# Forty up tiles ahead of the first down product, held partly in the weight ring, with the down tiles in dead arena space and the gates stored by reading round

## Chip, core and metric

The kernel runs on one core of a Trainium2 chip. The metric is the device time of one execution in microseconds (us); the change is judged by the median of several runs. In a profile the engines are PE (TensorE matmul), PEld (its weight loads), DVE (VectorE), ACT (ScalarE), POOL (GpSimd) and SP (SyncE, which here only issues DMAs).

## What is computed

One step of a hybrid decoder layer in float32 for 512 prompt tokens and 8 sample tokens: differential attention beside a Mamba-2 scan, a memory cross-attention, and a PEER feed-forward. The change touches only the last part:

```
q  = (t @ wq).reshape(T, 8, 2, 64)                # 8 heads, two halves
s  = einsum('thcd,chkd->thck', q, keys)           # 128 keys per half
sv, si = top_k(s, 16)
fs, fi = top_k(sv[..., 0, :, None] + sv[..., 1, None, :], 16)
eid = si0 * 128 + si1  (of the 16 chosen pairs)   # one of 16384 experts
act = gelu(einsum('td,thkd->thk', t, u_tab[eid]))
y   = einsum('thk,thkd->td', softmax(fs) * act, v_tab[eid])
```

## The kernel before

The feed-forward treats its tokens in two ways, side by side.

**Rows.** 272 of the 520 tokens (two blocks of 128, and 16 more) fetch their chosen experts: POOL gathers one expert row for each of 128 tokens (a tile `gs` of 128 x 2048, 1.05 MB, by an indirect DMA), DVE multiplies it (a dot product with `u_tab` rows at L2234, a scaled sum of `v_tab` rows at L2246). There are 544 such gathered tiles, called rows here. Four buffers hold them; POOL issues a gather when DVE has finished the row four before. `rows_by(st)` says how many rows DVE must have done after step `st` of the loop below: each step has a weight (`weight_of`), 1, or 0.5 in the first 8 and in some of the last steps, and 0 in the last 4.

**Dense.** The other 248 tokens go through all 16384 experts. An expert has a high index i and a low index n, 128 of each. PE makes 128 *up tiles* (`up_pe`, L2298: 16 matmuls into `pst`), one for each i; ACT applies Gelu (`up_act`, L2307) and writes the tile to `wt`; DVE multiplies it by gates (`gate_dve`, L2316, L2321); eight up tiles make a *round*, and from a round PE makes 16 *down products* (`down_pe`, L2331: 8 matmuls into `pj`), which DVE adds to `xb` (`down_dve`, L2340). Up tiles are loaded by SP into `ring[:, 0:2]` (1 MB each, two slots), down tiles into `ring[:, 2:4]` (0.5 MB each, four slots, `value_tile`). A load is issued when its slot is free: up tile j when up tile j-2 has been used, down tile n when n-4 has.

**Gates.** A gate is the softmax weight of an expert for a token, and zero for most. PE makes them from one-hot rows: for chunk q of four tokens (62 chunks, `NQ`) DVE writes the "highs" (L2386) and ACT the "lows" (L2402, L2405; for some chunks DVE at L2381), each in three buffers of `hots`; PE multiplies them (`gates_pe`, L2417), ACT copies the result to a staging tile (`gates_act`, L2433), and after four chunks stores it to DRAM from its own queue (L2436; the last two chunks L2439). Chunks 0 to 27 need the keys that DVE selects head by head (`later_keys`) and then a pick (`pick_dve`); chunks 28 to 61 need a second pick. PE turns the picked indices round in `flat_pe` (L2346).

**Order.** All orders are written out by hand. `experts_pe` first makes `EARLY` = 24 up tiles, with the gate chunks between them where `chunks(j)` puts them; this stretch is called the gate stage here. Then come 128 steps `st`: in steps 8 to 111 one up tile (number st + 16), and in every step down products 2st and 2st+1. The first down product needs round 0 gated, and that needs all gates stored and then loaded again (`gate_load`: 15 pieces of 512 bytes for each partition, and a second small DMA of 256-byte pieces). DVE and SP have loops of the same steps. SP's queue is strictly in order.

Of the kernel before, what the change touches and what calls it, by code (L numbers as in the profile page):

```python
# [20 lines left out]
P = 128  # L21
# [115 lines left out]
def decoder_step(nc, a):  # L137
    ctx = ExitStack()
    with ctx:
# [1788 lines left out]
        wt, at = carve(0, SLOTS * EG, TD)  # L1928
        hots, at = carve(at, 5, 4 * P)
        assert at <= SAMPLES, at  # L1930
        later, at = carve(SAMPLES, PH, 2 * PK)
# [4 lines left out]
        near8, at = carve(at, 2, PK)  # L1936
# [16 lines left out]
        pick8, at = carve(at, 3, P)  # L1953
        adot, at = carve(at, P)
        wexp, at = carve(at, P)
        sel, at = carve(at, 4, P)
        flat, at = carve(at, 3, TD)
        gts, at = carve(at, 2, EG * TS)
# [5 lines left out]
        spare, at = carve(at, 4 * P)  # L1964
        assert at <= ARENA, at
        lows = (hots[:, 0, :], hots[:, 1, :], hots[:, 2, :])
        highs = (hots[:, 3, :], hots[:, 4, :], spare)
        one8 = one[0:8 * TS, 0:TOPK, :]
        gate = (mixf[:, 0:D], mixf[:, D:2 * D])
        gd = dram("gates", (NBATCH, P, D))  # L1970
        gd8 = dram("gates8", (P, P * TS))
# [17 lines left out]
        def value_tile(n):  # L1989

            return ring[:, 2 + n % 4 // 2, n % 2 * EG * P:(n % 2 + 1) * EG * P]
# [24 lines left out]
        s_low = sem("s_low")  # L2016
        s_xadd = s_stn
# [243 lines left out]
        def rows_pool(pool):  # L2261
            for s in range(ROWS):
                b, n = s // (2 * P), s % P if s < 4 * P else s % XT
                up = s % (2 * P) < (P if s < 4 * P else XT)
                if n == 0 and up:
                    pool.wait_ge(*((s_eid, 1), (s_eid, 2), (s_p8, 16 * PH + 32 * XG))[b])
# [35 lines left out]
        def up_act(act, j):  # L2302
# [4 lines left out]
            act.activation(wt[:, j % EARLY, :], pst[:, j % 2, 0:TD], ACT.Gelu).then_inc(s_gl, 1)  # L2307

        def gate_dve(dve, j):
# [3 lines left out]
            if k == 0:  # L2313
                dve.wait_ge(s_gt[r % 2], 32 * (r // 2 + 1))
            w = wt[:, j % EARLY, 0:GD].rearrange("p (b t) -> p b t", t=16)
            dve.tensor_tensor(w, w, gate[r % 2][:, 0:NBATCH * P].rearrange("p (b n) -> p b n", n=P)[:, :, k * 16:(k + 1) * 16],  # L2316
                              ALU.mult).then_inc(s_w, 1)
            if k == EG - 1:
                s = r % SLOTS * EG
                w = wt[:, s:s + EG, GD:TD]  # L2320
                dve.tensor_tensor(w, w, gts[:, r % 2, :].rearrange("p (j t) -> p j t", t=TS), ALU.mult).then_inc(s_w, 1)  # L2321

        def down_pe(pe, n):
# [6 lines left out]
            for k in range(EG):  # L2330
                m = pe.matmul(sums(n), value_tile(n)[:, k * P:(k + 1) * P], wt[:, r % SLOTS * EG + k, :],  # L2331
# [39 lines left out]
        def highs_dve(dve, q):  # L2371

            if q == 0:
                dve.wait_ge(s_hout, 16)
# [14 lines left out]
        def lows_act(act, q):  # L2389

            if q == 0:
                act.wait_ge(s_hout, 16)
# [28 lines left out]
        def gates_act(act, q):  # L2421
# [558 lines left out]
```

## Time and profile before

| | |
|---|---|
| median of 3 runs | 3527.83 us (3520.11 to 3530.85) |
| span of the profiled execution | 3524.7 us |
| PE, DVE, POOL, ACT busy, share of the span | 92%, 63%, 29%, 15% |
| granted TensorE clock, mean | 0.959 of full speed |
| bytes moved by DMA | 1131.91 MB, 321 GB/s over the span |

The profiled execution's own time is its span, 3524.7 us; the median of the runs stands 3.1 us above it. Shares of busy time are averages over stages with different limits, so the stages are read one by one.

### The profile page before, as it was taken

The page shows a single profiled execution, that of the slowest core. Times are in us where ns is not written, and L with a number is a line of the kernel's source. Part 1 is how long each engine was busy: PE and PEld are TensorE (multiplying, and loading weights), DVE is VectorE, ACT ScalarE, POOL GpSimd, SP SyncE. Part 2 cuts the span into 40 slices and gives each one's busy share as a digit, 9 for nine tenths or more (in the row PEclk, how much of TensorE's full clock was granted, in tenths as well). Part 3 has the DMA queues.
Part 4 walks back from the last instruction along what each step waited for, and adds up shares of the span by engine and source line. Part 5 has one row for each costly group of instructions (what it writes and reads, how often), then busy time and mean ns, then how long its engine had stood idle before and what let it go on. Part 6 is the DMA issues. An engine that isn't in the chain of part 4 may idle for free.

```text
span 3524.7 us, 41022 instructions
## 1 busy us (share of the span) xinstructions
PE 3247.4 (92%) x15778; PEld 2804.6 (80%) x15778; DVE 2218.1 (63%) x3796; ACT 542.5 (15%) x1301; POOL 1024.3 (29%) x688
## 2 busy tenths in 40 slices
PE   8989889998998987669976999999999999999999
PEld 6866668877777766457866888999999989999998
DVE  2234654177885976689987985655556565655654
ACT  2221210202231310212665000000000000000000
POOL 0102210001331333421322242444444244444431
PEclk9999999999998999799987999999999999999999
DMA  4538774437895989775889899999999999999996
GB/s 180 195 102 313 277 289 155 160 137 275 349 406 210 399 351 413 285 301 195 341 311 331 305 384 412 388 391 403 394 401 388 382 407 406 390 396 392 388 386 260
DMA packets 226259, 1131.91 MB, mean 321 GB/s; under 512 B 25106, under 2 KB 68338, under 8 KB 115202
## 3 DMA queue, kind: packets, MB, share of 16 engines
q0 software_dynamic: 93776, 631.45, 45.6%
q1 hardware_dynamic: 129938, 481.57, 35.8%
q10 hardware_dynamic: 2352, 16.27, 1.2%
q8 instruction: 126, 2.06, 0.2%
q14 instruction: 67, 0.55, 0.0%
HBM read 1093.54 MB, written 35.64 MB: 320 GB/s over the span
## 4 chain that ended last, share of the span: by engine, by line
PE 68%; DVE 14%; DMA 9%; issue 3%; ACT 3%; SPq 2%; POOL 1%; POOLq 0%; DVEq 0%; ACTq 0%; another core or an unknown queue 0%
PE pj L2331 22%; PE pj L342 21%; PE pst L2298 19%; DVE wide L2246 3%; DMA gs<-in_peer_u,arena 3%; DVE gs L2234 2%; SPq L2463 1%; DMA ring<-in_w 1%; DMA out_ssm_s<-arena 1%; DMA ring<-in_up 1%; PE pj L1899 1%; DVE arena L2386 1%; ACT mix L2433 1%; POOL gs L2284 1%; DMA arena<-gates 1%
## 5 line engine op out<-in xcount | busy, mean ns | idle before, releaser
L2331 PE MATMUL pj<-arena,ring 128*128 128x248 f32 x4096 | 883.3, 375 | 29.9 <-DVE arena L2321 17.4
L2298 PE MATMUL pst<-hb,ring 128*128 128x248 f32 x4096 | 885.2, 375 | 14.2 <-DMA ring<-in_up 10.4
L2331 PEld LDWEIGHTS pj<-arena,ring 128*128 128x128 f32 x4096 | 783.7, 191 | 112.3 <-DVE arena L2321 17.8
L2298 PEld LDWEIGHTS pst<-hb,ring 128*128 128x128 f32 x4096 | 782.4, 192 | 95.2 <-DMA ring<-in_up 11.5
L2284 POOL DMA_INDIRECT gs<-in_peer_v,arena x272 | 481.7, 1771 | 877.2 <-DVE wide L2246 792.3
L2284 POOL DMA_INDIRECT gs<-in_peer_u,arena x272 | 461.4, 1696 | 872.5 <-DVE arena L2234 681.1
L2246 DVE SCALAR_TENSOR_TENSOR wide<-gs,arena,wide 128x2048 f32<-128x2048 f32 x271 | 636.7, 2349 | 71.5 <-DMA gs<-in_peer_v,arena 57.6
L2234 DVE CUSTOM_DVE_ANT_0 gs<-gs,wide 128x2048 f32<-128x2048 f32 x272 | 623.2, 2291 | 60.5 <-DMA gs<-in_peer_u,arena 43.7
L342 PE MATMUL pj<-hb,ring 128*128 128x256 f32 x2048 | 474.7, 386 | 4.4 <-DVE hb L276 3.2
L342 PEld LDWEIGHTS pj<-hb,ring 128*128 128x128 f32 x2048 | 390.2, 193 | 65.7 <-issue 10.6
L2340 DVE TENSOR_TENSOR xb<-pj,xb 128x248 f32<-128x248 f32 x256 | 104.6, 415 | 531.1 <-PE pj L2331 531.1
L342 PE MATMUL pj<-gs,ring 128*128 128x264 f32 x1792 | 426.7, 392 | 2.0 <-DVE gs L276 2.0
L342 PEld LDWEIGHTS pj<-gs,ring 128*128 128x128 f32 x1792 | 338.6, 192 | 72.1 <-issue 15.7
L2307 ACT ACTIVATE arena<-pst 128x248 f32<-128x248 f32 x128 | 48.3, 377 | 1536.1 <-PE pst L2298 1536.1
L342 PE MATMUL pj<-mix,ring 128*128 128x264 f32 (+1 forms) x1024 | 231.8, 390 | 15.5 <-DMA ring<-in_w 15.5
L342 PEld LDWEIGHTS pj<-mix,ring 128*128 128x128 f32 x1024 | 198.4, 194 | 48.3 <-DMA ring<-in_w 16.3
L596 DVE SCALAR_TENSOR_TENSOR arena<-arena,par 128x264 f32<-128x264 f32 (+1 forms) x32 | 15.7, 489 | 106.1 <-ACT arena L536 105.6
L2386 DVE TENSOR_SCALAR arena<-con,arena 128x128 f32<-128x128 f32 x248 | 69.6, 354 | 12.7 <-PE ptr L2417 5.4
L1899 PE MATMUL pj<-mix,ring 128*128 128x264 f32 (+1 forms) x256 | 61.4, 396 | 16.9 <-DVEq L305 15.9
L1899 PEld LDWEIGHTS pj<-mix,ring 128*128 128x128 f32 x256 | 49.1, 196 | 29.5 <-issue 20.9
L2402 ACT ACTIVATE arena<-con,arena 128x128 f32<-128x128 f32 x216 | 67.7, 387 | 3.0 <-ACT mix L2433 2.8
L624 POOL DMA_DIRECT2D out_k_a<-arena x8 | 4.5, 566 | 185.2 <-DVE arena L596 185.2
(394 smaller groups left out, 2116.3 us busy)
## 6 DMA issues: line engine op xcount, KB each, us to landing
ring<-in_w SPq DMA_DIRECT2D x160, 1024.0 KB, 6.7
ring<-in_up SPq DMA_DIRECT2D x128, 1024.0 KB, 9.0
ring<-in_down SPq DMA_DIRECT2D x256, 512.0 KB, 9.1
gates<-mix ACTq DMA_DIRECT2D x15, 1024.0 KB, 6.6
mix<-gates SPq DMA_DIRECT2D x16, 960.0 KB, 13.9
xb<-in_cache_k POOLq DMA_DIRECT2D x16, 512.0 KB, 6.3
wide<-in_cache_k POOLq DMA_DIRECT2D x16, 512.0 KB, 5.5
xb<-in_cache_v POOLq DMA_DIRECT2D x16, 512.0 KB, 10.4
```

The source lines that it names most:

```text
L342: m = pe.matmul(bank(cols, gi, stage, i, j), ring[:, tile % RING, c * P:(c + 1) * P], src[:, c, 0:cols], start=(c == 0), stop=(c == DC - 1))
L1899: m = pe.matmul(bank(cols, gi, "wo", n, 0), ring[:, tile % RING, k * P:(k + 1) * P], mix[:, c, 0:cols], start=(c == 0), stop=(c == XH - 1))
L2234: dve.tensor_tensor_reduce(out=row(s), in0=row(s), in1=hnat[:, :], scale=1.0, scalar=0.0, op0=ALU.mult, op1=ALU.add, accum_out=adot[:, n:n ...
L2246: dve.scalar_tensor_tensor(out=acc[:, :], in0=row(s), scalar=wexp[:, n:n + 1], in1=acc[:, :], op0=ALU.mult, op1=ALU.add).then_inc(s_used, 1)
L2284: pool.indirect_dma_start(out=row(s), out_offset=None, in_=a["peer_u"] if up else a["peer_v"], in_offset=bass.IndirectOffsetOnAxis(ap=whic ...
L2298: m = pe.matmul(pst[:, j % 2, 0:TD], ring[:, j % 2, c * P:(c + 1) * P], hb[:, c, XT:TA], start=(c == 0), stop=(c == DC - 1))
L2307: act.activation(wt[:, j % EARLY, :], pst[:, j % 2, 0:TD], ACT.Gelu).then_inc(s_gl, 1)
L2331: m = pe.matmul(sums(n), value_tile(n)[:, k * P:(k + 1) * P], wt[:, r % SLOTS * EG + k, :], start=(k == 0), stop=(k == EG - 1))
L2340: dve.tensor_tensor(xb[:, c, XT:TA], sums(n), xb[:, c, XT:TA], ALU.add).then_inc(s_ev, 1)
L2386: dve.tensor_scalar(highs[q % 3][:, i * P:(i + 1) * P], co("iota"), flat[:, 0, t:t + 1], flat[:, 2, t:t + 1], ALU.is_equal, ALU.mult).then ...
L2402: act.activation(low[:, i * P:(i + 1) * P], co("iota"), ACT.Abs, bias=flat[:, 1, t:t + 1], scale=-1.0).then_inc(s_low, 1)
L2433: act.activation(stage, src, ACT.Copy).then_inc(s_gev, 1)
```

## The change

It does six things. (1) `SLOTS` goes from 3 to 5 rounds, so that 40 up tiles, not 24, come ahead of step 0, and in the loop the up tile of a step is st + 32; the loop's last 32 steps, not 16, have no up tile, and weigh 0.5 for the rows. (2) Rounds 3 and 4 of each five lie in `ring[:, 2:4]` (`wt2`, `slot`). (3) Down tiles move to the arena: three slots where the one-hot rows lie, which are dead when the last gate chunk is done, and one over small tiles that are dead by then; the first four loads wait for that. (4) The gate chunks are spread over up tiles 4 to 21 and 23 to 36 instead of 4 to 17 and 19 to 21. (5) The gates lie in DRAM by reading round: a store now writes 16 pieces of 512 bytes for each partition (256 bytes in the last one), and a round's gates are one load of 7936 contiguous bytes for each partition. (6) The 16 small DMAs of `extra_choices` move from behind the first gate loads to behind the load of up tile 8.

```diff
-        NU, SLOTS, EARLY, STEPS = EG * EN, 3, 3 * EG, EG * EN
+        NU, SLOTS, HOME, STEPS = EG * EN, 5, 3, EG * EN
+        EARLY = SLOTS * EG
-        GATED = EARLY - EG
+        AHEAD, GATED = EARLY - EG, 2 * EG
...
-        wt, at = carve(0, SLOTS * EG, TD)
-        hots, at = carve(at, 5, 4 * P)
+        wt, at = carve(0, HOME * EG, TD)
+        wt2, _ = carve(0, (SLOTS - HOME) * EG, TD, of=ring[:, 2:4, :].rearrange("p a b -> p (a b)"))
+        HOTS = at
+        hots, at = carve(at, 6, 4 * P)
...
-            return ring[:, 2 + n % 4 // 2, n % 2 * EG * P:(n % 2 + 1) * EG * P]
+            at0 = SPENT if n % 4 == 3 else HOTS + n % 4 * EG * P
+            return arena[:, at0:at0 + EG * P]
+
+        def slot(r):
+
+            s = r % SLOTS
+            return wt[:, s * EG:(s + 1) * EG, :] if s < HOME else wt2[:, (s - HOME) * EG:(s - HOME + 1) * EG, :]
...
-            return 0.5 if st < EG or st >= STEPS - 2 * EG else 1.0
+            return 0.5 if st < EG or st >= STEPS - AHEAD else 1.0
...
-                act.dma_start(gd[n], gate[n % 2]).then_inc(s_gw[n % 2], 16)
+                act.dma_start(gd[:, :, n * P:(n + 1) * P].rearrange("r p c -> p r c"),
+                              gate[n % 2].rearrange("p (r c) -> p r c", c=P)).then_inc(s_gw[n % 2], 16)
...
             if n < 4:
-                sp.wait_ge(s_tile, LAST[N_TILES - 2 + n // 2])
+                sp.wait_ge(s_gm, NQ)
...
-            sp.dma_start(gate[r % 2][:, 0:NBATCH * P].rearrange("p (b n) -> p b n", n=P),
-                         gd[:, :, r * P:(r + 1) * P].rearrange("b p n -> p b n")).then_inc(s_gt[r % 2], 16)
-            sp.dma_start(gts[:, r % 2, :], gd8[:, r * EG * TS:(r + 1) * EG * TS]).then_inc(s_gt[r % 2], 16)
+            sp.dma_start(gate[r % 2][:, 0:GW], gd[r]).then_inc(s_gt[r % 2], 16)
...
-            for n in range(4):
-                down_load(sp, n)
             sp.wait_ge(s_turnc, 10)
             sp.dma_start(far[3, 0:XT], gate[1][0:XT, :]).then_inc(s_spill, 16)
             for j in range(2, EARLY):
+                if j == EARLY - 1:
+                    for n in range(4):
+                        down_load(sp, n)
                 up_load(sp, j)
+                if j == EG:
+                    extra_choices(sp)
...
-        FLAT = {2: 0, 18: 1}
+        FLAT = {2: 0, 22: 1}
+        LAST_GATES = EARLY - 4
...
-                if k < 18:
-                    return NQ_HALF * max(k - 3, 0) // 14
-                return NQ_HALF + (NQ - NQ_HALF) * min(k - 18, 3) // 3
+                if k < 22:
+                    return NQ_HALF * min(max(k - 3, 0), 18) // 18
+                return NQ_HALF + (NQ - NQ_HALF) * min(k - 22, LAST_GATES - 22) // (LAST_GATES - 22)
...
-                if EG <= st < STEPS - GATED:
-                    up_pe(pe, st + GATED)
+                if EG <= st < STEPS - AHEAD:
+                    up_pe(pe, st + AHEAD)
```

PE, in the second half of the gate stage. `pst<-hb,ring` is one up tile, `ptr` and `pov` are the two banks that take the gate chunks in turn. Before, from up tile 18 on:

```order
L2298 MATMUL pst<-hb,ring 128x248 x16
L2346 MATMUL pov<-con,arena 128x128 x3
L2352 MATMUL pov<-con,arena 128x8 x3
L2298 MATMUL pst<-hb,ring 128x248 x16
L2417 MATMUL ptr<-arena 128x128 x4
L2417 MATMUL pov<-arena 128x128 x4
L2417 MATMUL ptr<-arena 128x128 x4
L2417 MATMUL pov<-arena 128x128 x4
L2417 MATMUL ptr<-arena 128x128 x4
L2417 MATMUL pov<-arena 128x128 x4
```

With the change, from up tile 22 on:

```order
L2307 MATMUL pst<-hb,ring 128x248 x16
L2354 MATMUL pov<-con,arena 128x128 x3
L2360 MATMUL pov<-con,arena 128x8 x3
L2307 MATMUL pst<-hb,ring 128x248 x16
L2425 MATMUL ptr<-arena 128x128 x4
L2425 MATMUL pov<-arena 128x128 x4
L2307 MATMUL pst<-hb,ring 128x248 x16
L2425 MATMUL ptr<-arena 128x128 x4
L2425 MATMUL pov<-arena 128x128 x4
L2307 MATMUL pst<-hb,ring 128x248 x16
L2425 MATMUL ptr<-arena 128x128 x4
L2425 MATMUL pov<-arena 128x128 x4
```

The 34 chunks that stood behind three up tiles, 11 or 12 in a row, now stand two or three at a time behind fourteen.

SP, from the loads of the gate stage to the first ones of the loop. `in_up` and `in_down` are the up and down tiles, `mix<-gates` and `arena<-gates` the two DMAs of a gate load. Before:

```order
L2446 DMA ring<-in_up 128x2048 x22
L2461 DMA mix<-gates 128x15x128
L2463 DMA arena<-gates 128x64
L2461 DMA mix<-gates 128x15x128
L2463 DMA arena<-gates 128x64
L2468 DMA arena<-far 128x2048
L2446 DMA ring<-in_up 128x2048 x2
```

With the change:

```order
L2456 DMA ring<-in_up 128x2048 x30
L2463 DMA arena<-in_down 128x1024 x4
L2456 DMA ring<-in_up 128x2048
L2471 DMA mix<-gates 128x1984 x2
L2476 DMA arena<-far 128x2048
L2456 DMA ring<-in_up 128x2048 x2
L2463 DMA arena<-in_down 128x1024 x6
```

A gate load is one DMA instead of two, the first four down loads stand behind the load of up tile 38 (before, they stood ahead of up tile 2's), and the 16 small DMAs that followed the last of the rows of before are gone from there.

## Rows read from the trace of the kernel before

**Rows 1.** Busy us by engine (PE, PEld, DVE, ACT, POOL), clock, DMA share, GB/s.

```profile
1625.00:1800.00 175.00, 158.36 (x833) 144.03 (x832) 168.16 (x428) 89.47 (x195) 50.76 (x25) 0.95 0.78 303
1800.00:1930.00 130.00, 87.10 (x439) 78.86 (x439) 98.60 (x180) 81.30 (x172) 26.03 (x23) 0.76 0.85 305
1930.00:2062.00 132.00, 119.50 (x545) 106.56 (x545) 122.14 (x314) 4.76 (x8) 38.16 (x20) 0.95 0.86 316
2062.00:2180.00 118.00, 115.85 (x544) 104.52 (x544) 79.53 (x68) 3.02 (x8) 41.13 (x32) 0.98 1.02 413
2400.00:2600.00 200.00, 200.00 (x958) 181.68 (x957) 117.35 (x135) 5.66 (x15) 89.06 (x44) 1.00 1.00 395
```

**Rows 2.** Waits of PE from 1450 us on: us in total, times, longest.

```profile
PE pj L2331 <- DVE arena L2321: 17.4, 1, 17.4
PE pj L2331 <- DVE xb L2340: 12.5, 4, 6.0
PE pst L2298 <- DMA ring<-in_up: 10.4, 3, 7.7
```

**Rows 3.** PE's timeline: start, us, what, records, idle before and its releaser.

```profile
1650.07 14.89 PE L2298 MATMUL pst<-hb,ring 128*128 128x248 f32 x64
...
1681.75 1.05 PE L2417 MATMUL ptr<-arena 128*128 128x128 f32 x8
1682.64 1.06 PE L2417 MATMUL pov<-arena 128*128 128x128 f32 x8
...
1801.51 0.90 PE L2346 MATMUL pov<-con,arena 128*128 128x128 f32 x3 [7.85 <-DVEq L2194]
...
1929.98 5.33 PE L2331 MATMUL pj<-arena,ring 128*128 128x248 f32 x12 [17.41 <-DVE arena L2321]
...
3401.85 100.56 PE L2331 MATMUL pj<-arena,ring 128*128 128x248 f32 x480
```

**Rows 4.** DVE's timeline in the gate stage: highs of a head, three rows, start of the second pick.

```profile
1672.39 4.19 DVE L2386 TENSOR_SCALAR arena<-con,arena 128x128 f32<-128x128 f32 x16
...
1693.06 7.25 DVE L2246 SCALAR_TENSOR_TENSOR wide<-gs,arena,wide 128x2048 f32<-128x2048 f32 x3
...
1786.41 0.29 DVE L2175 TENSOR_TENSOR arena<-arena 128x128 f32<-128x128 f32 x1
```

**Rows 5.** ACT's timeline: the lows of one chunk, then the copy of another.

```profile
1850.28 1.24 ACT L2402 ACTIVATE arena<-con,arena 128x128 f32<-128x128 f32 x4
...
1852.09 1.06 ACT L2433 ACTIVATE mix<-ptr 128x512 f32<-128x512 f32 x1
```

**Rows 6.** The chain that ended last, in order of time, up to the first down product.

```profile
1898.36 2.07 ACT mix L2433 x2
...
1900.46 7.10 DMA gates<-mix
...
1908.05 19.01 DMA arena<-gates
...
1927.15 2.64 DVE arena L2316 x8
```

**Rows 7.** SP's own timeline: a small DMA, and a gate load in the loop.

```profile
1927.98 0.57 SPq L2489 DMA_DIRECT2D arena<-arena  x1
...
2151.95 18.22 SPq L2463 DMA_DIRECT2D arena<-gates  x1
```

**Rows 8.** DMA issues of the whole execution: KB each, median us to landing.

```profile
mix<-gates SPq DMA_DIRECT2D x16, 960.0 KB, 13.9
```

**Rows 9.** DMA issues of the stretch 1624 to 1800 us, same columns.

```profile
ring<-in_up SPq DMA_DIRECT2D x19, 1024.0 KB, 8.2
```

**Rows 10.** DMA issues of the stretch 3400 to 3500 us, same columns.

```profile
ring<-in_down SPq DMA_DIRECT2D x29, 512.0 KB, 5.8
```

**Rows 11.** All DMAs that touch the tensor gates, from issue to landing.

```profile
DMA to landing us min/median/max: 3.9/14.2/30.1
```

**Rows 12.** One 20 us stretch, columns as in the first group.

```profile
2120.00:2140.00 20.00, 20.00 (x97) 18.18 (x96) 13.01 (x12) 0.38 (x1) 4.68 (x5) 1.00 1.01 418
```

More of the change, by code:

```diff
@@ L1927, in decoder_step @@
         assert HEADS >= CROSS_B and at <= HSAVE, at
-        wt, at = carve(0, SLOTS * EG, TD)
-        hots, at = carve(at, 5, 4 * P)
-        assert at <= SAMPLES, at
-        later, at = carve(SAMPLES, PH, 2 * PK)
+        wt, at = carve(0, HOME * EG, TD)
+        wt2, _ = carve(0, (SLOTS - HOME) * EG, TD, of=ring[:, 2:4, :].rearrange("p a b -> p (a b)"))
+        HOTS = at
+        hots, at = carve(at, 6, 4 * P)
+        later, at = carve(at, PH, 2 * PK)
         near, _ = carve(at, 2, PK)
@@ L1956, in decoder_step @@
         sel, at = carve(at, 4, P)
+        SPENT = at
+        near8, at = carve(at, 2, PK)
+        pick8, at = carve(at, 3, P)
         flat, at = carve(at, 3, TD)
-        gts, at = carve(at, 2, EG * TS)
+        assert at >= SPENT + EG * P
         eid = arena[:, at:at + 3 * P].bitcast(I32).rearrange("p (a b) -> p a b", b=P)
@@ L1963, in decoder_step @@
         xsum, at = carve(at, XT)
-        spare, at = carve(at, 4 * P)
         assert at <= ARENA, at
         lows = (hots[:, 0, :], hots[:, 1, :], hots[:, 2, :])
-        highs = (hots[:, 3, :], hots[:, 4, :], spare)
+        highs = (hots[:, 3, :], hots[:, 4, :], hots[:, 5, :])
         one8 = one[0:8 * TS, 0:TOPK, :]
         gate = (mixf[:, 0:D], mixf[:, D:2 * D])
-        gd = dram("gates", (NBATCH, P, D))
-        gd8 = dram("gates8", (P, P * TS))
+        GW = NBATCH * P + EG * TS
+        gd = dram("gates", (EN, P, GW))
         far = dram("far", (4, P, D))
@@ L2016, in decoder_step @@
         s_low = sem("s_low")
+        s_xch = sem("s_xch")
         s_xadd = s_stn
@@ L2306, in up_act @@
                 act.wait_ge(s_v, (j // EG - SLOTS + 1) * EN)
-            act.activation(wt[:, j % EARLY, :], pst[:, j % 2, 0:TD], ACT.Gelu).then_inc(s_gl, 1)
+            act.activation(slot(j // EG)[:, j % EG, :], pst[:, j % 2, 0:TD], ACT.Gelu).then_inc(s_gl, 1)
         def gate_dve(dve, j):
@@ L2313, in gate_dve @@
             if k == 0:
-                dve.wait_ge(s_gt[r % 2], 32 * (r // 2 + 1))
-            w = wt[:, j % EARLY, 0:GD].rearrange("p (b t) -> p b t", t=16)
+                dve.wait_ge(s_gt[r % 2], 16 * (r // 2 + 1))
+            w = slot(r)[:, k, 0:GD].rearrange("p (b t) -> p b t", t=16)
             dve.tensor_tensor(w, w, gate[r % 2][:, 0:NBATCH * P].rearrange("p (b n) -> p b n", n=P)[:, :, k * 16:(k + 1) * 16],
@@ L2318, in gate_dve @@
             if k == EG - 1:
-                s = r % SLOTS * EG
-                w = wt[:, s:s + EG, GD:TD]
-                dve.tensor_tensor(w, w, gts[:, r % 2, :].rearrange("p (j t) -> p j t", t=TS), ALU.mult).then_inc(s_w, 1)
+                w = slot(r)[:, :, GD:TD]
+                dve.tensor_tensor(w, w, gate[r % 2][:, NBATCH * P:GW].rearrange("p (j t) -> p j t", t=TS), ALU.mult).then_inc(s_w, 1)
         def down_pe(pe, n):
@@ L2330, in down_pe @@
             for k in range(EG):
-                m = pe.matmul(sums(n), value_tile(n)[:, k * P:(k + 1) * P], wt[:, r % SLOTS * EG + k, :],
+                m = pe.matmul(sums(n), value_tile(n)[:, k * P:(k + 1) * P], slot(r)[:, k, :],
                               start=(k == 0), stop=(k == EG - 1))
@@ L2518, in experts_sp @@
             up_load(sp, EARLY + 1)
-            extra_choices(sp)
             for st in range(-2, STEPS):
-                if st - EG >= 0 and st + 2 + 2 * EG < NU:
-                    up_load(sp, st + 2 + 2 * EG)
+                if st - EG >= 0 and st + 2 + AHEAD < NU:
+                    up_load(sp, st + 2 + AHEAD)
                 for n in (2 * st + 4, 2 * st + 5):
@@ L2576, in experts_act @@
             for st in range(STEPS):
-                if EG <= st < STEPS - GATED:
-                    up_act(act, st + GATED)
+                if EG <= st < STEPS - AHEAD:
+                    up_act(act, st + AHEAD)
                 if st == LATE + PH:
```

22 lines of the change are left out of this document (10 added, 12 removed).

## Prediction

> **What bounds the kernel now.** I read the table of stretches first [rows 1]. From about 2062 us on PE is the bound: in 2400 to 2600 it is busy for all of the 200 us, at full clock. DMA is nearly full there too, 395 GB/s at a share of 1.00. Ahead of that PE is not full: in 1800 to 1930 it is busy 87 of 130 us at 0.76 of its clock, and that busy time is stretched by the clock. Then the waits of PE [rows 2]: the longest, 17.4 us, is that of the first down product for its gated round; DVE's sums into `xb` cost 12.5 us, late up tiles 10.4. The chain to the first down product [rows 6] says what the 17.4 us is: after the last copy of gates a store of 7.1 us, the load of the gates of 19.0, eight multiplications on DVE of 2.6. Last, PE's timeline [rows 3]: 480 records of down products take 100.56 us, so 32 records, which are two down products or one up tile, take 6.70 us. A gate chunk takes 0.89 us (from 1681.75 to 1682.64).
>
> So the first down product starts at T1 = 1930.0, and the rest to the span's end takes 3524.7 - 1930.0 = 1594.7 us. Its tiles are 128 pairs of down products and 104 up tiles, 232 x 6.70 = 1554.4. The remaining 40.3 us are waits [rows 2], cold tiles behind them, the extra sums and the last output.
>
> **The change, part by part.**
>
> *The loop.* It has 88 up tiles, not 104: 216 x 6.70 = 1447.2 us. That is 107.2 us taken out of a stretch that PE bounds. What they cost is how much later T1 comes.
>
> *Gate stage, first half.* Up to the end of up tile 2 nothing that PE waits for changes, so up tile 3 starts at 1650.1 as before [rows 3]. Then come up tiles 3 to 21 with 28 chunks, 19 x 6.70 + 28 x 0.89 = 152.2 us, to 1802.3. DVE is no longer ahead of PE. It has three buffers, so it can write the highs of chunk 27 only when chunk 24 is multiplied, which on PE stands behind up tile 20: 1650.1 + 18 x 6.70 + 25 x 0.89 = 1793. Then come one chunk of highs (1.1 us, a quarter of 4.19), three rows (7.25) [rows 4], and the second pick, 15.1 us (from 1786.41 [rows 4] to PE's transposes at 1801.51 [rows 3]). The transposes come at 1793 + 23.5 = 1816.5, 15 us later than before. PE, free at 1809, waits 7.5 us, as it waited 7.85 before.
>
> *Second half.* From 1818, fourteen up tiles, 93.8 us, and 34 chunks, 30.3. Of three chunks in a row the third waits for lows that ACT makes only behind the up tile's Gelu, 1.8 us, and for a copy of 1.06 [rows 5], against the 1.8 us that two chunks take on PE: about 1.2 us each, in six groups less those with shared lows, 6 us. A first up tile at half clock adds 2. The last chunk is done at about 1950. Before, the 34 chunks were paced by ACT and DVE, with PE waiting between them; now PE's up tiles fill that time.
>
> *From the last gate to T1.* 1.5 us of copies as the chain shows [rows 6], then the last two stores. They now write short pieces; the trace shows only loads of such pieces, 13.9 us median [rows 8], against 7.1 for the store of long ones. Between these bounds I take the upper, since the piece is the same: landed at 1965.5. The gate load now has long rows, like an up tile: 8.2 us at the load of this stage [rows 9] instead of 19.0. With 2.8 us on DVE, T1 = 1976.5. PE has up tiles 37 to 39 until 1972, so by the lower bound (7.1) T1 would be 1972 all the same. The four down loads, issued as the last chunk ends, have over 20 us and need 5.8 each [rows 10].
>
> One rule of the Trainium skill prices the pieces lower ("DMA: Bandwidth & Descriptors", section "Why small descriptors are slow (HBM only)"): some three fabric cycles for each descriptor beside its 32-byte beats, for 512 bytes 19 cycles for 16. An estimate by it is 7.1 x 19/16 = 8.4 us for the store; T1 would again be PE's 1972, and the time 4 us lower. The measured 13.9 beside 8.2 is a factor of 1.7, so the trace does not agree with it.
>
> *Sixteen small DMAs* at 0.57 us [rows 7] and the step between them: 10 us on SP behind the load of up tile 8. The load of up tile 9 is issued 3 us late; it has 9.4 us of cover (one tile, three chunks) for 8.2, so PE may wait 2 us, once. The same 10 us go from SP's queue at 1928.
>
> *Steps 0 to 10* stay bound by DVE, busy 122 of 132 us [rows 1], mostly with the later head selections, which are not touched. The weights now sum to 106, not 114, so 333 rows stand at 3.14 a full step, not 2.92: one row more by step 10, 2.4 us.
>
> *The loop's gate loads.* Before, the second DMA of each could block SP (18.22 us at 2152 [rows 7]), and the up tile behind it came 7.7 us late [rows 2]. With one DMA of long rows this goes: -8 us with the cold tile behind. This is bounded by zero and by the 10.4 us of all late up tiles.
>
> *DMA in the loop.* A full step moves 1.05 MB up, 1.05 MB down, 3.14 rows of 1.05 MB and an eighth of a gate load of 1.02 MB: 5.52 MB in 13.4 us, 412 GB/s. By the same count before had 5.28 MB, 394 GB/s, and the table shows 395, so the count is good. What can DMA give? 413 GB/s over 118 us and 418 in a stretch inside it, with PE at 20.00 of 20 [rows 1, 12]. So it fits, by 1%. I charge 6 us of scattered waits, between nothing and rival two. In the last 32 steps the pace is 2.70 MB in 6.70 us, 402 GB/s.
>
> *Sum.* T1 1976.5 + 1447.2 + (40.3 + 2.4 - 8 + 6) = 3464.4 us of span; with the 3.1 us by which the median stands above the profiled span, 3467.5. I say 3466.
>
> **The rivals.**
>
> *One, more free than that.* If the gate stage took the extra up tiles with no delay of T1 beyond its 17.4 us wait, T1 would be near 1940 and the time 3430. For it: PE is idle or cold for much of 1800 to 1930. Against it: 134 us of tiles and chunks cannot fit in the 98 us that the second half took. Chance 0.05; 3430 to 3445.
>
> *Two, DMA becomes the bound of the loop.* The loop's steps 8 to 123 move 88 x 5.52 + 28 x 2.70 + 2 = 563 MB. At 413 GB/s that is 1363 us, under PE's 88 x 13.4 + 28 x 6.70 = 1367. At 395, the rate that the loop held, it is 1425, +58: 3524, no change; halfway, at 404, +27: 3493. For it: the share is 1.00 at 395 already, with three gathers queued. Against it: DMA moved 413 to 418 when more was asked [rows 1, 12], and 395 is just what PE's pace asks. Chance 0.14: 0.09 below the bound of a measurable gain, 0.05 at it.
> The Trainium skill would make it worse ("HBM Reference", section "Specifications (TRN2)"): about 358 GB/s effective for a core when both of a pair are running. At 358 the 563 MB take 1573 us, an estimate of +206. This core runs alone and held 395 to 418, so here the trace decides against 358.
>
> *Three, up loads bound the gate stage.* With two slots, a load has one up tile and the chunks on both sides of it, 9.4 us in the first half (10.3 before) and 11 in the second. It needs 8.2 [rows 9], and now competes with stores of short pieces. If landing took half as long again, 12.3, a tile would take (12.3 + 6.7)/2 = 9.5 us, not 8.1, for 33 tiles: +46, 3512. For it: no spare slot. Against it: PE shows no such wait at 8.5 us a tile. Chance 0.10, from 3485 to 3515, nearly all of it a gain.
>
> *Four, slower: the stores hold up the gates.* Two staging tiles, so the copies of batch n wait for store n-2, and stores follow one another in one queue. A batch of four chunks takes 15.6 us in the second half. If a store took S, the second half would take 8.5 S; at S = 23 that is 64 us more and the gain is gone; at 30.1, the longest of any DMA of gates [rows 11], the second half grows by 124 and the first, seven batches, by 58: 3648. For it: writes of short pieces are not in the trace, and those of the last store are half as long again. Against it: the median of reads is 13.9, and that under a fuller load. Chance 0.08 slower, 0.03 for something milder, near 3500.
>
> *That the up tiles do not move.* PE's order is fixed and shows 40 ahead of the first down product, so this cannot be.
>
> **How the numbers follow.** The forecast, 3450 to 3485, has 0.60; rival one 0.05; two 0.14; three 0.10; four 0.11. The predicted time is the forecast's. The range must leave out no more than 2 in 10: from 3440 (leaving 0.03 of rival one) to 3512 (leaving four's 0.08, two's 0.05 and 0.02 of three). About 0.3%, 10.6 us, can be told from no change. Faster by more: 0.60 + 0.05 + 0.09 + 0.09 + 0.03 = 0.86; within it: 0.05 + 0.01 = 0.06; slower: 0.08.
>
> **What the profile will show.** First down product at 1965 to 1990 (before 1930). The second transposes at 1816; their wait 7 us again. Stores of gates at 12 to 15 us, gate loads under 10 instead of 13.9, and no SP row over 5 us beside them. In the loop 13.4 us a step at 410 to 415 GB/s with PE full; in the last 32 steps 6.7 us. Wrong would make it: PE waiting for `in_up` or `in_down` in many steps of the loop (rival two), for `in_up` ahead of T1 (three), or ACT waiting for its stores (four).

## The result

The changed kernel took 3499.2 us (median of 4 runs, 3495.7 to 3499.6) beside 3528.3 us for the kernel before: a ratio of 0.992, 95% interval 0.9902 to 0.9938. It is faster, by 29 us and not by the 62 that the prediction gave; 3499 lies in the range of 3440 to 3512, but outside the forecast of 3450 to 3485. The profiled execution of the changed kernel spans 3497.4 us, 33.0 more than the predicted sum of 3464.4.

PE's timeline of the changed kernel: start, us, what, records, idle before and its releaser. The rows answer to [rows 3].

```profile
1653.38 14.86 PE L2307 MATMUL pst<-hb,ring 128*128 128x248 f32 x64
...
1705.10 9.68 PE L2307 MATMUL pst<-hb,ring 128*128 128x248 f32 x32 [3.84 <-DMA ring<-in_up]
...
1829.37 0.90 PE L2354 MATMUL pov<-con,arena 128*128 128x128 f32 x3 [7.28 <-DVEq L2203]
...
1964.62 13.55 PE L2307 MATMUL pst<-hb,ring 128*128 128x248 f32 x64
1989.92 8.93 PE L2307 MATMUL pst<-hb,ring 128*128 128x248 f32 x32 [11.75 <-DMA ring<-in_up]
2003.25 27.05 PE L2339 MATMUL pj<-arena 128*128 128x248 f32 x120 [4.40 <-DVE arena L2329]
```

The rows stand for: up tiles 3 and 4, up tile 9 (late, and slower behind its wait), the second transposes (PE turning round the second pick, with which the second half begins), up tiles 37 and 38 behind the last chunk, up tile 39, and the first down product. T1 is 2003.25, where 1976.5 was predicted. The chain that ended last, in order of time, as in [rows 6]:

```profile
1963.54 0.37 ACTq L2444
...
1964.01 2.05 ACT mix L2441 x2
1966.08 29.53 DMA gates<-mix
1995.68 4.65 DMA mix<-gates
...
2000.42 2.50 DVE arena L2325 x8
```

The last store of gates, half a megabyte in 256-byte pieces, landed 29.5 us behind its issue; the gate load behind it took 4.65 us, where the load of [rows 6] took 19.0. The store ahead of it in the same queue, the last of 1 MB, was issued at 1963.5 and took 30.6 us. Behind it, the last store also held up the engine that issued it. Its one row (shortest, median and longest in ns, time of the first and last):

```profile
L2448 ACTq DMA_DIRECT2D gates<-mix x1: 22112/22112/22112, 1966.1 to 1966.1; - x1
```

Past T1 the kernel does what the sum counted on. The stretch 2180 to 3200 (busy us of PE, PEld, DVE, ACT, POOL; clock, DMA share, GB/s), as in [rows 1]:

```profile
2180.00:3200.00 1020.00, 1020.00 (x4878) 926.86 (x4877) 630.24 (x607) 29.23 (x78) 230.76 (x249) 1.00 1.02 416
```

PE is busy for all of it. Waits of PE, as in [rows 2], the three that bear on this:

```profile
PE pj L2339 <- DVE xb L2348: 17.4, 4, 10.9
PE pst L2307 <- DMA ring<-in_up: 16.9, 3, 11.8
...
PE pj L2339 <- DMA arena<-in_down: 9.0, 5, 4.4
```

The long wait for the gated round has become 4.4 us, but up tile 39 is late by 11.75 us just ahead of it and ends at 1998.85. So two things were late together: had the gates alone been in time, T1 would have come at most 4.4 us sooner.

Counted from the start of the expert stage (the first up tile, 1624.34 before and 1626.36 after), T1 came at 305.6 us before, was predicted at 352.2 and came at 376.9. The rest behind T1 took 1594.7 before, was predicted at 1487.9 and took 1494.2. So 24.7 of the 33.0 us are in the gate stage, 6.3 behind T1, and 2.0 ahead of the stage.

### The profile page after: what moved, and what is told of

The parts are those of the page before. It is cut to its first block, busy times and chain, and to the rows that moved or that the text cites. A ratio compares the mean times of both kernels' runs of the same rounds, so it can differ in the third digit from the quotient of the medians.

```text
span 3497.4 us, 40989 instructions
## 1 busy us (share of the span) xinstructions
PE 3238.8 (93%) x15778; PEld 2795.6 (80%) x15778; DVE 2211.0 (63%) x3796; ACT 544.4 (16%) x1301; POOL 768.4 (22%) x688
## 4 chain that ended last, share of the span: by engine, by line
PE 71%; DVE 12%; DMA 10%; issue 3%; ACT 2%; POOL 1%; SPq 1%; POOLq 0%; DVEq 0%; another core or an unknown queue 0%; ACTq 0%
PE pst L2307 22%; PE pj L2339 22%; PE pj L342 20%; DMA gs<-in_peer_u,arena 3%; DVE wide L2255 2%; DVE gs L2243 2%; DMA ring<-in_w 1%; DMA arena<-in_down 1%; DMA out_ssm_s<-arena 1%; DMA gates<-mix 1%; PE pj L1899 1%; DMA xb<-in_cache_v 1%; POOL gs L2293 1%; PE pov L2425 1%; DMA arena<-in_state_ssm 1%
## 5 line engine op out<-in xcount | busy, mean ns | idle before, releaser
L2307 PEld LDWEIGHTS pst<-hb,ring 128*128 128x128 f32 x4096 | 783.4, 192 | 101.4 <-DMA ring<-in_up 17.9
L2293 POOL DMA_INDIRECT gs<-in_peer_v,arena x272 | 363.6, 1337 | 1018.0 <-DVE wide L2255 949.8
L2339 PE MATMUL pj<-arena 128*128 128x248 f32 x2560 | 556.2, 377 | 26.5 <-DVE xb L2348 17.4
L2339 PEld LDWEIGHTS pj<-arena 128*128 128x128 f32 x2560 | 492.3, 193 | 80.9 <-issue 18.8
L2293 POOL DMA_INDIRECT gs<-in_peer_u,arena x272 | 323.5, 1189 | 990.9 <-DVE arena L2243 812.2
L2339 PE MATMUL pj<-ring,arena 128*128 128x248 f32 x1536 | 329.7, 374 | 4.8 <-DMA arena<-in_down 4.6
L2339 PEld LDWEIGHTS pj<-ring,arena 128*128 128x128 f32 x1536 | 292.5, 191 | 36.5 <-DMA arena<-in_down 6.9
L342 PE MATMUL pj<-mix,ring 128*128 128x264 f32 (+1 forms) x1024 | 232.1, 390 | 15.6 <-DMA ring<-in_w 15.6
L342 PEld LDWEIGHTS pj<-mix,ring 128*128 128x128 f32 x1024 | 198.6, 194 | 48.4 <-DMA ring<-in_w 16.4
L2316 ACT ACTIVATE arena<-pst 128x248 f32<-128x248 f32 x80 | 30.2, 377 | 893.8 <-PE pst L2307 893.8
L2348 DVE TENSOR_TENSOR xb<-pj,xb 128x248 f32<-128x248 f32 x256 | 97.0, 410 | 101.2 <-PE pj L2339 101.2
L2316 ACT ACTIVATE ring<-pst 128x248 f32<-128x248 f32 x48 | 18.0, 377 | 490.0 <-PE pst L2307 467.8
## 6 DMA issues: line engine op xcount, KB each, us to landing
mix<-gates SPq DMA_DIRECT2D x16, 992.0 KB, 15.3
```

Source lines behind the costliest of these rows:

```text
L342: m = pe.matmul(bank(cols, gi, stage, i, j), ring[:, tile % RING, c * P:(c + 1) * P], src[:, c, 0:cols], start=(c == 0), stop=(c == DC - 1))
L2293: pool.indirect_dma_start(out=row(s), out_offset=None, in_=a["peer_u"] if up else a["peer_v"], in_offset=bass.IndirectOffsetOnAxis(ap=whic ...
L2307: m = pe.matmul(pst[:, j % 2, 0:TD], ring[:, j % 2, c * P:(c + 1) * P], hb[:, c, XT:TA], start=(c == 0), stop=(c == DC - 1))
L2316: act.activation(slot(j // EG)[:, j % EG, :], pst[:, j % 2, 0:TD], ACT.Gelu).then_inc(s_gl, 1)
L2348: dve.tensor_tensor(xb[:, c, XT:TA], sums(n), xb[:, c, XT:TA], ALU.add).then_inc(s_ev, 1)
```

## The experiments

Twelve runs, each the changed kernel with the edit that is shown (`...` stands for further lines) or named. The second transposes and T1 are counted from the stage's start, since that start lies anywhere from 1620.1 to 1628.9 in these profiles; "rest" is the span behind T1.

| | second transposes behind start | last store to land | T1 behind start | rest | time |
|---|---|---|---|---|---|
| before | 177.2 | 7.1 | 305.6 | 1594.7 | 3528 |
| changed | 203.0 | 29.5 | 376.9 | 1494.2 | 3499.2 |
| e1 small store from SP | 201.6 | 22.7 | 377.6 | 1492.9 | 3492.2 |
| e2 down loads behind the gates | 198.7 | 24.5 | 368.6 | 1501.0 | 3495.2 |
| e3 small DMAs in pairs | 196.2 | 29.6 | 370.1 | 1494.3 | 3495.1 |
| e4 samples' gates first | 201.9 | 27.9 | 374.0 | 1492.6 | 3493.7 |
| e5 rows read ahead | 201.8 | 14.2 | 360.6 | 1492.5 | 3476.5 |
| e6 last gates earlier | 205.8 | 28.7 | 386.1 | 1491.7 | 3503.9 |
| e7 gates by token | 203.4 | 14.4 | 376.1 | 1511.7 | 3517.6 |
| e8 24 up tiles ahead | 177.3 | 31.5 | 315.8 | 1581.4 | 3526.4 |
| e9 rows read behind | 201.7 | 44.2 | 390.3 | 1495.9 | 3514.6 |
| e10 as e5, timed | 200.4 | 14.0 | 360.1 | 1493.6 | 3481.9 |
| e11 three edits | 198.0 | 14.6 | 362.4 | 1494.9 | 3480.3 |
| e12 rows off the pick | 195.3 | 14.2 | 355.0 | 1492.3 | 3470.4 |

The times of e1 to e9 are single executions, and e10 shows what that is worth: its four lie between 3477.3 and 3485.4. The times of e10 to e12 are medians of 4, 4 and 5, beside the parts of one profiled execution. Where the first half is the same, the second transposes still scatter from 198.7 to 205.8.

### Why is the last store slow? Three experiments

**e1.** The small store is issued by SP.

```diff
-                act.dma_start(gd[:, :, NBATCH * P:GW]...).then_inc(s_gw[n % 2], 16)
...
                 if j == EARLY - 1:
+                    sp.wait_ge(s_gev, NQ)
+                    sp.dma_start(gd[:, :, NBATCH * P:GW]...).then_inc(s_gw[NBATCH % 2], 16)
                     for n in range(4):
```

> Only the last store of gates, of 256-byte pieces, is moved from ACT's queue to SP's, ahead of the first four down loads. In the changed kernel it blocks ACT for 22.1 us and lands after 29.5, and the first down product starts at T1 = 2003.3. Theory A (it stands behind the 2048 pieces of the store before it on ACT's queue): it lands in 10 to 13 us, no row of ACT over 5 us is left there, and T1 is 1985 to 1990. Theory B (pieces of 256 bytes are slow by themselves): 25 to 30 us again, T1 2000 to 2005, and SP is blocked instead of ACT. Theory C (DMA is full of gathers, down loads and up tile 39 just then): 15 to 20 us, as it is now ahead of the down loads, and the down loads come late instead, T1 about 1995.

It took 22.7 us, between what theories B and C gave. SP's timeline (start, us, what) shows where the block went:

```profile
1958.39 0.38 SPq L2518 DMA_DIRECT2D gates<-mix  x1
1958.82 18.97 SPq L2461 DMA_DIRECT2D arena<-in_down  x4
1977.83 0.49 SPq L2454 DMA_DIRECT2D ring<-in_up  x1
```

Here the DMA behind a store of 2048 pieces waits on SP's queue, as it did on ACT's: the first of the four down loads took 16.7 us to issue. Up tile 39 was now issued at 1977.8, PE waited 18.2 us for it, and that tile alone set T1, which stayed where it was. Theory A, that the store of the other kind ahead of it is the cause, is out.

**e2.** The first four down loads are issued behind the first two gate loads.

```diff
-                if j == EARLY - 1:
-                    for n in range(4):
-                        down_load(sp, n)
                 up_load(sp, j)
...
             gate_load(sp, 1)
+            for n in range(4):
+                down_load(sp, n)
```

> The first four down loads are issued behind the loads of the gates of the first two rounds, and no longer ahead of up tile 39. Theory C (the last small store lands late because four down loads, gathers and up tile 39 fill DMA): it lands in 12 to 18 us instead of 29.5, up tile 39 in 10 instead of 18.4, and T1 is near 1990, if the down loads, 6 us each, do not become the last to come. Theories A (queue of ACT) and B (short pieces): 26 to 30 us as before, T1 2003 to 2010.

24.5 us: 5 less, not the 12 or more of theory C. T1 came 8.3 us sooner. The rest behind T1 grew by 7 us, nearly all in the last steps of the loop, where down tiles came late ten times (11.5 us) and not five; why, no run shows.

**e4.** The two chunks of the samples' gates are made first in the second half (`place(q)` gives each chunk its batch and part).

```diff
-            n = q // 4
+            m, n, part = place(q)
...
-            if q == NQ - 1:
+            if n == NBATCH and part == 1:
```

> The two chunks of the samples' gates are made first in the second half, not last, so that the store of 256-byte pieces goes out some 130 us earlier and the last store is one of 512-byte pieces, the only one behind the last gates. Theories A (queue) and B (short pieces): it lands in 9 to 15 us as the others did (9.1 median), T1 1982 to 1988. Theory C (contention of that moment): 20 to 28 us for this one too, T1 1994 to 2002. By B the small store, early, still takes 20 us or more; by A it takes 12 or less if the store before it has landed.

The small store, alone at 1841, landed in 4.4 us, and the last store, now of 512-byte pieces, in 27.9:

```profile
L2461 ACTq DMA_DIRECT2D gates<-mix x1: 367/367/367, 1841.0 to 1841.0; - x1
...
DMA to landing us min/median/max: 4.4/4.4/4.4
```

```profile
1963.76 27.94 DMA gates<-mix
```

So pieces of 256 bytes are not slow by themselves: theory B is out, and what counts is the moment. The DMA queues of the changed kernel in two stretches of 6 us (packets, MB, share of the 16 engines) show what the moment is. First 1978 to 1984, then 1990 to 1996; q10 is ACT's queue with the stores, q0 POOL's with the gathers, q1 SP's with the weights.

```profile
q0 software_dynamic: 220, 1.63, 64.2%
q1 hardware_dynamic: 213, 0.80, 32.6%
q10 hardware_dynamic: 221, 0.11, 6.2%
```

```profile
q10 hardware_dynamic: 3325, 1.16, 74.2%
q0 software_dynamic: 28, 0.10, 4.0%
```

While gathers run, the stores move as many packets as they do, 221 for 220, and SP's queue 213; but the stores' packets are of 500 bytes and the gathers' of 7.4 KB. When the gathers stop, 3325 pieces go in 6 us. With the down loads away (e2, 1970 to 1976) it is the same, 238 for 236, though SP's queue moved only 98:

```profile
q0 software_dynamic: 236, 1.73, 68.2%
q1 hardware_dynamic: 98, 0.67, 26.5%
q10 hardware_dynamic: 238, 0.12, 6.7%
```

This is theory D: the gathers' queue and the stores' queue take turns, one packet each, so that a store of short pieces is done only when the gathers are. The gathers stop only when DVE, having read its six rows (`R_LAST`) behind the last highs, waits for the gates, and so for the store itself.

The Trainium skill says as much ("DMA: Bandwidth & Descriptors", section "Queues, rings and completion order"): each DMA engine goes round its queues packet by packet. The page puts a packet at some 9 to 17 descriptors. The trace agrees on the turns between these two queues, 221 for 220, and not on the size: a turn moved 500 bytes of the store, one piece.

### Theory D, tried from both sides

**e5.** DVE's six rows are read earlier, one more in six places of the second half.

```diff
-                    rows_dve(dve, o, R_GATE)
-            rows_dve(dve, o, R_LAST)
+                    rows_dve(dve, o, R_GATE + (q in (29, 33, 37, 41, 45, 49)))
```

> Theory D, formed on the runs so far: the DMA queues take turns packet by packet, so a store of 256- or 512-byte pieces moves one piece for each 8 KB packet of a gather or a weight load, and stands nearly still until the gathers stop (in the changed kernel 172 to 224 pieces in each 6 us from 1966 to 1990, then 3325 in the next 6 when the gathers have stopped). Here the six rows that DVE reads behind its last highs are read earlier, one more in six of the seventeen places of the second half, and nothing else: the gathers have stopped when the last two stores go out, and only the first down loads and up tile 39 stand against them. Theory D: the last store lands in 12 to 16 us instead of 29.5, and T1 is 13 to 18 us earlier counted from the stage's start (376.9 in the changed kernel), 359 to 364. If it is plain bandwidth or the order in the queue, gathers matter little: 26 to 30 us, T1 374 to 378 behind the stage's start.

14.2 us, T1 360.6: as theory D had it. The chain, then PE's timeline:

```profile
1960.24 14.17 DMA gates<-mix
1974.47 4.87 DMA mix<-gates
```

```profile
1972.60 6.96 PE L2307 MATMUL pst<-hb,ring 128*128 128x248 f32 x32 [0.25 <-DMA ring<-in_up]
1982.27 33.73 PE L2339 MATMUL pj<-arena 128*128 128x248 f32 x160 [2.71 <-DVE arena L2329]
```

Up tile 39 is no longer late either, and ACT was held for 0.96 us, not 22.1, to issue the last store. Against SP's queue alone the stores do better than one for one: 1634 packets for 287 from 1960 to 1966.

```profile
q10 hardware_dynamic: 1634, 0.82, 55.0%
q1 hardware_dynamic: 287, 1.07, 44.8%
```

**e9.** The reverse: six more rows behind the last highs.

```diff
-                    rows_dve(dve, o, R_GATE)
-            rows_dve(dve, o, R_LAST)
+                    rows_dve(dve, o, R_GATE * (q not in (29, 33, 37, 41, 45, 49)))
+            rows_dve(dve, o, R_LAST + 6)
```

> The reverse of the run with the rows read ahead: six rows of the second half are moved behind DVE's last highs, so that twelve and not six follow there. Theory D (a store of short pieces moves one piece for each packet of a gather, until the gathers stop): the gathers stop six rows later, at some 4 us a row, so the last store lands in 48 to 56 us instead of 29.5 and T1 comes 395 to 404 us behind the stage's start instead of 376.9. If only the down loads and up tile 39 hold the store up: 28 to 34 us as before, since those have landed by 1990, and T1 375 to 382.

44.2 us and T1 390.3: less than I gave, and far from what the other theory gave. The chain:

```profile
1965.01 44.23 DMA gates<-mix
2009.31 4.73 DMA mix<-gates
```

The last rows came faster than 4 us each: DVE read at 1990.65, 1993.29 and 1995.98, when the down tiles and up tile 39 had landed. From 1990 to 1996 SP's queue moved nothing, and the other two took turns exactly:

```profile
q0 software_dynamic: 318, 2.33, 92.5%
q10 hardware_dynamic: 318, 0.16, 9.0%
```

Six rows more or less move the store's landing by 15 us either way and T1 by 13 and 16. An estimate from bytes gives the same: six rows are 6.3 MB, 15 us at the 416 GB/s of the loop. So the stores wait out whatever the gathers still have to move. Equal shares by bytes would not fit: the 1.6 MB of the last two stores, at a third of 416 GB/s, would be done in some 11 us with or without six more rows.

**e7.** Gates stored by token in long pieces, as before, and loaded in short ones.

```diff
-                act.dma_start(gd[:, :, n * P:(n + 1) * P].rearrange("r p c -> p r c"), ...)
+                act.dma_start(gd[n], gate[n % 2])
...
-            sp.dma_start(gate[r % 2][:, 0:GW], gd[r])
+            sp.dma_start(gate[r % 2][:, 0:NBATCH * P]..., gd[:, :, r * P:(r + 1) * P]...)
+            sp.dma_start(gate[r % 2][:, NBATCH * P:GW], gd8[:, r * EG * TS:(r + 1) * EG * TS])
```

> The gates are stored as in the kernel before, in long pieces by token, and loaded in two DMAs of short pieces; all else of the change stays. Theory D: the short pieces change sides and starve as loads instead. The last two stores land in 5 to 9 us; the first gate load in 20 to 30, so T1 moves by less than 8 us; and in the loop, where the gathers never stop, the gate loads take over 20 us (15.4 in the changed kernel) and block SP for up to 20 us each, so that PE waits for up or down tiles there: the rest behind T1 is 5 to 25 us longer than 1494.2. My prediction's price for this part was 8 us in the loop. If the pieces do not matter: T1 20 us earlier, the loop as it is.

T1 is the same within 1 us (376.1): the last store took 14.4 us (I gave 5 to 9), and the first gate load, issued at 1982.5, let DVE begin only at 2001.1. Up tile 39 was late by 15.6 us and ended at the same moment as the gates. The rest is 17.5 us longer. SP's row of the second gate load, and PE's waits from 2200 to 3200:

```profile
L2472 SPq DMA_DIRECT2D mix<-gates x16: 3112/13750/23020, 1982.9 to 3356.7; - x16
```

```profile
PE pst L2308 <- DMA ring<-in_up: 13.9, 2, 7.4
```

So storing by round gains nothing on the way to T1, where the short pieces only change from the load to the store; it gains 17.5 us in the loop, where SP is no longer blocked.

### The other terms

**e3.** The sixteen small DMAs stand in pairs behind the loads of up tiles 8 to 15 (`extra_choices` now takes the range of pairs).

```diff
-                if j == EG:
-                    extra_choices(sp)
+                if EG <= j < EG + XG:
+                    extra_choices(sp, j - EG, j - EG + 1)
```

> The sixteen small DMAs on SP, in a row behind the load of up tile 8 in the changed kernel (11.8 us of SP, and PE waits 3.84 us for up tile 9, which then takes 9.68 us instead of 6.86), stand in pairs behind the loads of up tiles 8 to 15. If they are what puts the first half 10 us off: that wait and the cold tile go, the second transposes come at 1820 to 1823 instead of 1829.4, and T1 at 1994 to 1998. If the first half is set by DVE and the clock: the wait goes, but the transposes stay at 1827 to 1830 and T1 at 2001 to 2004.

The stage started 2.6 us later than in the changed kernel; from its start the second transposes came 6.8 us sooner and T1 as much. The trace of the changed kernel has the same sum at up tile 9, a wait of 3.84 and a tile slower by 2.82, and e3 has neither. So the small DMAs cost near 6.7 us, and not 2; the time to the second transposes alone could not show it in one run, since it scatters by 7 us.

**e6.** The last gates stand behind up tile 32.

```diff
-        LAST_GATES = EARLY - 4
+        LAST_GATES = EARLY - 8
```

> Only the spread of the gate chunks changes: the last ones stand behind up tile 32, not 36, so that seven up tiles (47 us) and not three lie between the last gate and the first down product. If the chain from the last gate to T1 (38.6 us: store 29.5, load 4.7, DVE 2.9) is what PE waits for, and the chunks, now 3.4 for an up tile, still fit beside the tiles: no wait for the gated round, T1 set by PE, 352 to 358 us behind the stage's start instead of 376.9, and the time 18 to 25 us lower. If the denser chunks are set by ACT and DVE, as they were in the kernel before: the second half grows by 10 us or more and the gain is under 12 us.

Slower: T1 came 9.2 us later. The wait for the gates is gone and two others have come: chunks paced by ACT and DVE, and up tiles with no chunks between them, which two slots do not feed in time. PE's timeline:

```profile
1929.17 1.39 PE L2425 MATMUL ptr<-arena 128*128 128x128 f32 x8 [2.19 <-ACT mix L2441]
...
1974.35 15.28 PE L2307 MATMUL pst<-hb,ring 128*128 128x248 f32 x64 [4.03 <-DMA ring<-in_up]
...
2010.51 33.63 PE L2339 MATMUL pj<-arena 128*128 128x248 f32 x160
```

**e8.** 24 up tiles ahead, with the slots and the spread of chunks of before.

```diff
-        NU, SLOTS, HOME, STEPS = EG * EN, 5, 3, EG * EN
+        NU, SLOTS, HOME, STEPS = EG * EN, 3, 3, EG * EN
...
-        FLAT = {2: 0, 22: 1}
+        FLAT = {2: 0, 18: 1}
```

> All of the change but its main part: 24 up tiles ahead of the first down product, with three slots of weights and the spread of chunks of the kernel before; the ring, the down tiles, the gates by round and the small DMAs stay as changed. By the two traces the 16 tiles take 107.2 us out of the loop and brought T1 71 us later, so without them the time should go back by 30 to 45 us, to 3528 to 3545, if the other parts together gain nothing; if they gain 10 us or more by themselves, 3510 to 3520.

3526.4 us, just under the first range. The other parts bring 13.3 us behind T1 (1594.7 to 1581.4) and lose 10.2 ahead of it, all of it behind the second transposes; the sixteen tiles bring 87.2 and lose 61.1. Here too the last store took 31.5 us.

### What the findings are worth together

**e10** is e5 again, timed.

> The kernel with the six rows read ahead, timed: 3474 to 3482 us, 0.984 to 0.987 of the kernel before, where the changed kernel has 0.992. If the 3476.5 of its one run was luck of the stage's start (1621.7, in other runs up to 1628.9), 3480 to 3486.

Ratio 0.9875 (0.9854 to 0.9896), just above the 0.984 to 0.987 of the expectation; 3481.9 us lies in both of its ranges and does not decide between them. The gain is beyond noise: the interval of the changed kernel, 0.9902 to 0.9938, lies above.

**e11** adds e3 and e4 to e5.

> The six rows read ahead, the sixteen small DMAs in pairs behind the loads of up tiles 8 to 15, and the samples' gates made first, together. Theory: the first part brings T1 from 376.9 to 360.6 us behind the stage's start, the pairs some 6 more (they took 196.2 instead of 201 to 203 us to the second transposes), the samples first some 3: 351 to 354, and the rest stays at 1492 to 1495: 3465 to 3472 us, 0.982 of the kernel before. If PE's tiles bound T1 already with the rows read ahead, the third part brings nothing: 354 to 357, 3469 to 3476.

T1 362.4, 0.9866 (0.9846 to 0.9885): no better than e10 by more than the interval, and a miss of both expectations. The pairs brought 2 to 4 us to the second transposes. The second half took that back: it is 4.3 us longer than in e10, and most of the loss stands where ACT waited 5.25 us for a staging tile. The chain, then ACT's timeline:

```profile
1900.54 24.78 DMA gates<-mix
```

```profile
1925.41 1.02 ACT L2454 ACTIVATE mix<-ptr 128x512 f32<-128x512 f32 x1 [5.25 <-DMA gates<-mix]
```

The tile was not the small store's, which had gone out at 1836, but that of an ordinary store of 1 MB, which took 24.8 us in the middle of the second half. e12, which has no samples first, has such a wait too, 5.9 us behind a store of 23.4, without losing as much by it. So rows read ahead bring their contention to where they are read, and whether the samples' gates first cost anything is open. The last store, now alone, took 14.6, as long as two in e10.

**e12** has e5, e3, and no rows between the last highs of the first half and the second pick.

```diff
-                rows_dve(dve, o, R_SEL)
+                rows_dve(dve, o, (4, 4, 4, 3, 3, 3, 3, 0)[hd])
```

> The six rows read ahead and the small DMAs in pairs, as before, and the three rows that DVE reads between its last highs of the first half and the second pick are read behind earlier heads (4, 4, 4, 3, 3, 3, 3, 0 rows for the eight heads instead of 3 each). If the second transposes come late because DVE, held by its three buffers, does three rows (7.25 us) and the pick behind the last highs: PE's wait of 7.28 us for the pick goes to under 1, the second transposes come 188 to 192 us behind the stage's start instead of 198 to 203, and T1 349 to 353; 3467 to 3474 us. If the rows crowd the earlier heads and DVE's highs come late there instead: PE waits for highs in the first half, and T1 stays at 355 to 361, 3475 to 3482.

3470.4 us, 0.9841 (0.9828 to 0.9855): faster than the changed kernel, and below e10, with intervals that touch. PE's timeline:

```profile
1818.18 0.55 PE L2354 MATMUL pov<-con,arena 128*128 128x128 f32 x3 [3.10 <-DVEq L2203]
...
1977.90 33.73 PE L2339 MATMUL pj<-arena 128*128 128x248 f32 x160 [2.74 <-DVE arena L2329]
```

The wait for the pick fell from 7.28 to 3.10 and not under 1; the second transposes came at 195.3, 3 us above what was expected, and T1 at 355.0, 2 above.

## Why the prediction was right and wrong

**Right: the sign and the main exchange.** The tiles taken out of the loop are paid for only once, by T1, and the loop stays bound by PE. Rival two did not come: the loop moved 416 GB/s with PE busy 1020 of 1020 us, against the 412 that I had counted. The size was off here too: by e8 the sixteen tiles bring 87.2 us behind T1 and not 107.2, since more waits stand there. That the sum behind T1 still came within 6.3 us is partly luck, as the other parts brought more than the 8 that I gave for storing by round (13.3 together by e8, 17.5 for the storing by e7).

**The step that failed: "landed at 1965.5".** I gave the last two stores 13.9 us, by the median of reads of such pieces, and let T1 follow at 1976.5. They took 30.6 and 29.5. That is 15.6 us over, of which the gate load gave 3.5 back (4.65 for 8.2): from the end of the last chunk to T1 I had 26.5 us and the trace has 38.6. These 12.1 us are the largest part of the 24.7 in the gate stage; 10.8 are in its first half and 1.8 in its second. The price of a piece was not at fault. The stores of 1 MB in the gate stage have a median of 6.6 us in the kernel before, in long pieces, and of 8.3 in the changed kernel, in short ones:

```profile
gates<-mix ACTq DMA_DIRECT2D x15, 1024.0 KB, 6.6
```

```profile
gates<-mix ACTq DMA_DIRECT2D x15, 1024.0 KB, 8.3
```

What was wrong is that I priced the store by its pieces and not by who shares the DMA engines with it. The gathers of DVE's six rows run just then, and a store of short pieces gets one of them for each gather packet (e5, e9). The 13.9 itself was a price of the loop's traffic: with long rows the gate loads took 15.3 us there, and with short ones in the same loop 17.9 (e7). In e5 the last store took 14.2 us and the way from the last chunk to T1 23.5, near what I had forecast; that the 13.9 fits there is luck.

The same contention delayed up tile 39, which I had on time, and this second error is nearly as large: PE had it done only 4.4 us ahead of T1, and in e1 it alone set T1. That the last two stores are slow by 15 us for the gathers' sake is shown; the 14 us that are left in e5 stand against the down loads and up tile 39, which is argued from the packet counts and was not tried by taking both away.

The Trainium skill's price for short pieces ("DMA: Bandwidth & Descriptors", section "Why small descriptors are slow (HBM only)"), which I set aside, was 19 for 16, a ratio of 1.19. The medians above give 1.26 and the gate loads in the loop 1.17, so the trace agrees with it better than with my 1.7, which set a load of the loop against one of the gate stage. The 8.4 us worked out from it were for the half-megabyte store, whose pieces are of 256 and not 512 bytes, and say nothing of a store under gathers.

**The small DMAs** were mis-sized: near 6.7 us (e3), where I named 2 and put none in the sum. With 1.3 us of slower first tiles, a wait of 1.3 for up tile 14 and some 1.5 us that no run accounts for, the second transposes came 10.8 us later behind the stage's start than I had them (192.2). The mechanism ahead of them, DVE held by three buffers and then late with the pick, was right: the wait was 7.28 us where I said 7.5, and e12 takes 4 of them away.

**The second half** took 135.3 us to the end of the last chunk, 133.5 predicted. (By its own terms the prediction's 1972 for up tiles 37 to 39 is 1970; of the sum nothing rests on it.)

**Storing by round** is worth 17.5 us in the loop (e7), not 8; that the fuller loop makes the difference is likely, as all the other parts together bring 13.3 with 24 tiles ahead (e8), but not shown. The gate loads did not fall under 10 us there; their median is 15.3, but they block nobody.

**Behind T1** 6.3 us more than the sum: the stretch that I called steps 0 to 10, which runs to the down products of step 12, took 3.6 us more than before (2.4 predicted), and down tiles came late five times for 9.0 us in the last 32 steps, with slower tiles behind, where I had charged 6 in all. No run tests these, nor the 2.0 us ahead of the stage, where starts scatter by 9 us.

**Rival four**, in its milder case, stood where the time came out, near 3500, at a chance of 0.03. It had the right place: stores of up to 30.6 us did come, but only the last two, and not in every batch, where the others took 5.4 to 14.9. Its mechanism, ACT waiting for a store in mid-stage, cost nothing here and came with the rows read ahead, at up to 5.9 us (e12).

## What to carry to other kernels

A DMA of short pieces is priced by the queues that are busy beside it at that moment, not by its own median: count packets by queue in a short stretch around it. Where such a transfer ends a critical chain, stop the bulk transfers of other queues ahead of it, by moving the work that asks for them, and look at what they slow down where they now stand (e11, e12). Changing which side of a round trip has the short pieces gains only on the side where something waits.

## What the hardware showed that I had not expected

- One for one: 221 packets of the stores for 220 of the gathers in 6 us, at 0.11 and 1.63 MB, and 318 for 318 in e9; against SP's queue alone 1634 for 287 (e5).
- The same store of 2048 pieces of 256 bytes took 4.4 us at 1841 in e4 and 29.5 us at 1966 in the changed kernel, there behind another store and beside gathers.
- A DMA issued behind a store of 2048 pieces blocked its issuer while gathers ran: ACT for 22.1 us (17.2 in e2, 25.6 in e9), SP for 16.7 in e1. In e5, with the gathers gone, ACT was held for 0.96.
- DMA moved 416 GB/s at a share of 1.02 for 1020 us without a wait of PE.
